# Gate tables on ScalarE and VectorE: products of the one-hot tables moved, second selection summed by halves

### Which function is being tuned?

```python
s = jnp.einsum('thpd,hpkd->thpk', q, sub_keys).astype(f32)
top_s, top_i = lax.top_k(s, K)                                   # first selection, K = 16
cand_s = (top_s[:, :, 0, :, None] + top_s[:, :, 1, None, :]).reshape(T, H, K * K)
cand_i = (top_i[:, :, 0, :, None] * PEER_KEYS + top_i[:, :, 1, None, :]).reshape(T, H, K * K)
best_s, best_pos = lax.top_k(cand_s, K)                          # second selection
expert_idx = jnp.take_along_axis(cand_i, best_pos, axis=-1)
gate = jax.nn.softmax(best_s, axis=-1)
...
act = jnp.einsum('td,ted->te', x_blk, u[i_blk]).astype(f32)
hid = jax.nn.gelu(act, approximate=False) * g_blk
return jnp.einsum('te,ted->td', hid.astype(v.dtype), v[i_blk])
```

### What was edited?

ScalarE now multiplies the high parts, token by token, with the gate as a per-partition scale read in f32 (`gf`, which replaces `gr`); VectorE multiplies the low parts one loop step after it built the one-hot tables. In the second selection ScalarE first spreads the positions over the 16 places (`oh16`), VectorE compares in place, and the sum over 16 places is taken in four halving additions in place of one reduction.

```diff
@@ second_dve
         def equal(w):
-            dve.wait_ge(s_sec, n0 + 53)
+            dve.wait_ge(s_secx, 3 * tc + 1 + w)
...
-            dve.tensor_tensor(oh16[:, w, :].rearrange("p (s a) -> p s a", a=16),
-                              baf[:, w, :].unsqueeze(2).to_broadcast([128, 128, 16]),
-                              iob[:, :].unsqueeze(1).to_broadcast([128, 128, 16]), ALU.is_equal).then_inc(s_sec, 1)
+            o3 = oh16[:, w, :].rearrange("p (s a) -> p s a", a=16)
+            dve.tensor_tensor(o3, o3, iob[:, :].unsqueeze(1).to_broadcast([128, 128, 16]), ALU.is_equal).then_inc(s_sec, 1)
...
-        def total(w):
-            dve.wait_ge(s_sec, n0 + (55, 57)[w])
-            dve.tensor_reduce(slot[:, k2, w, :], oh16[:, w, :].rearrange("p (s a) -> p s a", a=16), AX.X,
-                              ALU.add).then_inc(s_sec, 1)
+        def total(w, k):
+            o3, n = oh16[:, w, :].rearrange("p (s a) -> p s a", a=16), 8 >> k
+            dve.wait_ge(s_sec, n0 + (57 if k == 0 else 56 + 2 * k + w))
+            out = o3[:, :, 0:n] if n > 1 else slot[:, k2, w, :].unsqueeze(2)
+            dve.tensor_tensor(out, o3[:, :, 0:n], o3[:, :, n:2 * n], ALU.add).then_inc(s_sec, 1)
...
         elif part == 10:
-            total(0)
-            total(1)
+            for k in range(4):
+                for w in range(2):
+                    total(w, k)
@@ gate_pe
         if j == 0:
-            pe.wait_ge(s_oh, 4 * k + 4)
+            pe.wait_ge(s_oh, 3 * k + 3)
@@ up_act
         for m in range(128):
             if m < 127:
                 split_hi(act, W_U + m + 4)
+            if m in EXPS:
+                act.wait_ge(s_sec, SEC_N * EXPS[m] + 53)
+                for w in range(2):
+                    act.activation(oh16[:, w, :].rearrange("p (s a) -> p s a", a=16),
+                                   baf[:, w, :].unsqueeze(2).to_broadcast([128, 128, 16]), ACT.Copy).then_inc(s_secx, 1)
             act.wait_ge(s_wuse, W_U + m + 1)
...
             act.activation(gl[:, m % NL, :], ps[B_U[m]][:, SP:T], ACT.Gelu).then_inc(s_gl, 1)
...
+            if m in GATE:
+                gate_high_act(act, GATE[m])
             if m in GMUL:
                 gate_copy(act, 2 * GMUL[m])
                 gate_copy(act, 2 * GMUL[m] + 1)
...
-                if tc > 1:
-                    act.wait_ge(s_iob, tc + 1)
-                act.activation(gr[:, :], ps[gate_bank(tc)][:, 256:384], ACT.Copy).then_inc(s_it, 1)
+                act.activation(gf[:, ts], ps[gate_bank(tc)][:, 256:384], ACT.Copy).then_inc(s_it, 1)
@@ up_dve
             if m - 1 in TURN:
                 gate_parts_dve(dve, TURN[m - 1])
+            if m - 1 in GATE:
+                gate_low_dve(dve, GATE[m - 1])
             if m in GATE:
...
                 hot = oh[k % 2]
                 for o, w in ((hot[2], 1), (hot[0], 0)):
-                    dve.tensor_tensor(o, iota2[:, :, :].unsqueeze(1).to_broadcast([128, 4, 128, 2]), of_slot(iT[:, w, :]),
+                    dve.tensor_tensor(o, iota2[:, :, :].unsqueeze(1).to_broadcast([128, 4, 128, 2]), of_group(iT[:, w, :], k),
                                       ALU.is_equal).then_inc(s_oh, 1)
-                dve.wait_ge(s_oh, 4 * k + 1)
-                dve.tensor_tensor(hot[1], hot[2], of_slot(gT[:, 0, :]), ALU.mult).then_inc(s_oh, 1)
-                dve.wait_ge(s_oh, 4 * k + 3)
-                dve.tensor_tensor(hot[2], hot[2], of_slot(gT[:, 1, :]), ALU.mult).then_inc(s_oh, 1)
...
+    def gate_high_act(act, k):
+        hot = oh[k % 2]
+        act.wait_ge(s_oh, 3 * k + 1)
+        for j in range(8):
+            t = 8 * k + j
+            o = act.activation(hot[1][:, j // 2, :, j % 2], hot[2][:, j // 2, :, j % 2], ACT.Copy, scale=gf[:, t:t + 1])
+        o.then_inc(s_it, 1)
+
+    def gate_low_dve(dve, k):
+        low = oh[k % 2][2]
+        dve.wait_ge(s_it, 9 + k + 1)
+        dve.tensor_tensor(low, low, of_group(gT[:, 1, :], k), ALU.mult).then_inc(s_oh, 1)
```

More of the change, by code:

```diff
@@ L170, in build_program @@
     gT = sb("gT", [128, 2, ND], F16, scope=turned)
-    gr = sb("gr", [128, 128], scope=turned)
+    gf = sb("gf", [128, ND], scope=turned)
     iota2 = sb("iota2", [128, 128, 2], F16, scope=turned)
     oha = sb("oh", [128, 3, 4, 128, 2], F16, scope=turned)
-    rest = sb("rest", [128, max(4, 4 * NR + 6 * ND - 2 * ND - 128 - 128 - 3 * 512)], scope=turned)
+    rest = sb("rest", [128, max(4, 4 * NR + 6 * ND - 3 * ND - 128 - 3 * 512)], scope=turned)
     top = ExitStack()
@@ L1711, in build_program @@
         DOT.setdefault(46 + _k * 81 // SP, []).append(_k)
-    SEC_N = 62
+    SEC_N = 68
     def second_dve(dve, tc, part):
@@ L1781, in second_dve @@
         elif part == 10:
-            total(0)
-            total(1)
+            for k in range(4):
+                for w in range(2):
+                    total(w, k)
         elif part == 11:
-            dve.wait_ge(s_secx, tc + 1)
+            dve.wait_ge(s_secx, 3 * tc + 3)
             dve.tensor_reduce(den[:, :], g3, AX.X, ALU.add).then_inc(s_sec, 1)
-            dve.wait_ge(s_sec, n0 + 60)
+            dve.wait_ge(s_sec, n0 + 66)
             dve.reciprocal(den[:, :], den[:, :]).then_inc(s_sec, 1)
-            dve.wait_ge(s_sec, n0 + 61)
+            dve.wait_ge(s_sec, n0 + 67)
             full = den[:, :].unsqueeze(2).to_broadcast([128, 8, 16])
@@ L1927, in up_dve @@
                     dve.wait_ge(s_gm, 8 * (k - 1))
-                def of_slot(row):
-                    return row[:, 8 * k:8 * k + 8].rearrange("p (c t) -> p c t", t=2).unsqueeze(2).to_broadcast(
-                        [128, 4, 128, 2])
                 hot = oh[k % 2]
                 for o, w in ((hot[2], 1), (hot[0], 0)):
-                    dve.tensor_tensor(o, iota2[:, :, :].unsqueeze(1).to_broadcast([128, 4, 128, 2]), of_slot(iT[:, w, :]),
+                    dve.tensor_tensor(o, iota2[:, :, :].unsqueeze(1).to_broadcast([128, 4, 128, 2]), of_group(iT[:, w, :], k),
                                       ALU.is_equal).then_inc(s_oh, 1)
-                dve.wait_ge(s_oh, 4 * k + 1)
-                dve.tensor_tensor(hot[1], hot[2], of_slot(gT[:, 0, :]), ALU.mult).then_inc(s_oh, 1)
-                dve.wait_ge(s_oh, 4 * k + 3)
-                dve.tensor_tensor(hot[2], hot[2], of_slot(gT[:, 1, :]), ALU.mult).then_inc(s_oh, 1)
             for k in DOT.get(m, ()):
@@ L1949, in up_dve, with of_group @@
                 h_mul(dve, m - 125)
+    def of_group(row, k):
+        return row[:, 8 * k:8 * k + 8].rearrange("p (c t) -> p c t", t=2).unsqueeze(2).to_broadcast([128, 4, 128, 2])
+    def gate_high_act(act, k):
[9 more added lines that the diff above has]
+        dve.tensor_tensor(low, low, of_group(gT[:, 1, :], k), ALU.mult).then_inc(s_oh, 1)
     def gate_parts_dve(dve, tc):
@@ L1956, in gate_parts_dve @@
         dve.wait_ge(s_it, 3 * tc)
-        dve.tensor_tensor(gT[:, 1, ts], gr[:, :], gT[:, 0, ts], ALU.subtract).then_inc(s_iob, 1)
+        dve.tensor_tensor(gT[:, 1, ts], gf[:, ts], gT[:, 0, ts], ALU.subtract).then_inc(s_iob, 1)
     def fetch_pool(pool, k):
```

### What does the profiler show before the change?

One profiled execution on the slowest core, in us unless ns is written; L12 is line 12 of the kernel. 1 busy time (PEld: TensorE's weight loads), 2 busy tenths in 40 slices (PEclk: granted clock), 3 DMA queues, 4 the chain that ended last, 5 costly groups with the idle time before them and its releaser, 6 DMA issues.

```text
span 2526.8 us, 35751 instructions
## 1 busy us (share of the span) xinstructions
PE 2516.0 (100%) x13652; PEld 2191.4 (87%) x13652; DVE 1609.6 (64%) x3032; ACT 1035.0 (41%) x1624; POOL 1001.8 (40%) x548
## 2 busy tenths in 40 slices
PE   9999999999999999999999999999999999999999
PEld 7789899999999988888888888888889877988888
DVE  5746989899999978888888656610216275730112
ACT  6634344444444433333333534522324365532332
POOL 3323344545555523333332044444442424254442
PEclk9999999999999999999999999999999999999999
DMA  4413255689999999999999332223322322232231
GB/s 139 142 59 119 90 156 163 216 286 372 390 397 397 327 328 339 360 349 352 354 347 342 128 117 84 92 96 97 100 93 75 125 84 74 69 117 94 99 100 59
DMA packets 193482, 488.08 MB, mean 193 GB/s; under 512 B 18560, under 2 KB 84256, under 8 KB 193056
## 3 DMA queue, kind: packets, MB, share of 16 engines
q1 hardware_dynamic: 156304, 351.49, 41.5%
q0 software_dynamic: 36864, 134.23, 14.2%
q10 hardware_dynamic: 144, 0.07, 0.0%
HBM read 442.71 MB, written 42.88 MB: 192 GB/s over the span
## 4 chain that ended last, share of the span: by engine, by line
PE 95%; ACT 1%; DVE 1%; POOL 1%; DMA 1%; issue 0%; SPq 0%; ACTq 0%; DVEq 0%; POOLq 0%
PE ps L314 30%; PE ps L316 30%; PE ps L315 30%; PE ps L1817 2%; PE ps L2838 1%; PE ps L2935 1%; PE ps L1627 1%; PE ps L2898 1%; POOL wl L303 1%; DMA wraw<-in_w_in 1%; PE ps L528 0%; ACT wh L295 0%; POOL Xl L587 0%; PE ps L2323 0%; DVE tmpb L1204 0%
## 5 line engine op out<-in xcount | busy, mean ns | idle before, releaser
L295 ACT ACTIVATE wh<-wraw 128x1024 fp32r<-128x1024 f32 x483 | 509.8, 1059 | 1178.7 <-PE ps L316 1165.3
L303 POOL TENSOR_TENSOR wl<-wraw,wh 128x1024 fp32r<-128x1024 f32 x252 | 615.0, 2447 | 929.5 <-ACT wh L295 819.2
L314 PE MATMUL ps<-Xh,wh 128*128 128x512 f32 (+2 forms) x2328 | 826.3, 355 | 2.7 <-DVE wl L1309 0.8
L316 PE MATMUL ps<-Xh,wl 128*128 128x512 f32 (+2 forms) x2328 | 814.5, 350 | 0.0
L315 PE MATMUL ps<-Xl,wh 128*128 128x512 f32 (+2 forms) x2328 | 814.4, 350 | 0.0
L314 PEld LDWEIGHTS ps<-Xh,wh 128*128 128x128 f32 x2328 | 438.4, 188 | 45.5 <-issue 6.1
L316 PEld LDWEIGHTS ps<-Xh,wl 128*128 128x128 f32 x2328 | 438.3, 188 | 38.4
L315 PEld LDWEIGHTS ps<-Xl,wh 128*128 128x128 f32 x2328 | 438.8, 188 | 36.1 <-issue 0.2
L303 DVE TENSOR_TENSOR wl<-wraw,wh 128x1024 fp32r<-128x1024 f32 x231 | 282.6, 1224 | 79.8 <-ACT wh L295 79.1
L314 PE MATMUL ps<-wh,Hh 128*128 128x512 f32 x768 | 299.0, 389 | 0.0
L316 PE MATMUL ps<-wh,Hl 128*128 128x512 f32 x768 | 298.8, 389 | 0.0
(11 more groups left out here) (336 smaller groups left out, 3012.5 us busy)
## 6 DMA issues: line engine op xcount, KB each, us to landing
wraw<-in_uT SPq DMA_DIRECT2D x128, 512.0 KB, 5.9
wraw<-in_v SPq DMA_DIRECT2D x128, 512.0 KB, 5.9
wraw<-in_up SPq DMA_DIRECT2D x128, 512.0 KB, 3.4
gA_scratch<-gl SPq DMA_DIRECT2D x122, 192.0 KB, 7.0
gl<-gA_scratch SPq DMA_DIRECT2D x122, 192.0 KB, 6.2
gG_scratch<-gbuf SPq DMA_DIRECT2D x64, 256.0 KB, 8.7
lg<-gG_scratch SPq DMA_DIRECT2D x64, 256.0 KB, 6.3
wraw<-in_w_q SPq DMA_DIRECT2D x24, 512.0 KB, 3.5
```

The source lines that it names most:

```text
L295: act.activation(wh[:, n % 4, :], wraw[:, n % 4, :], ACT.Copy).then_inc(s_wh, 1)
L303: pool.tensor_tensor(wl[:, n % 4, :], wraw[:, n % 4, :], wh[:, n % 4, :].bitcast(F32), ALU.subtract).then_inc(s_wl, 1)
L314: pe.matmul(o, ah, bh, start=start, stop=False)
L316: return pe.matmul(o, al, bh, start=False, stop=stop)
```

### What were the times without the change?

| | us |
|---|---|
| median of 3 runs | 2528.64 |
| the profiled execution, its own time | 2528.59 |
| its span | 2526.8 |
| TensorE busy | 2516.0 |
| VectorE busy | 1609.6 |
| ScalarE busy | 1035.0 |
| one tile of the up stage without gate matmuls, from one `wh` split to the next | 4.16 |
| one tile of the up stage with 16 gate matmuls | 5.16 |
| VectorE's dot products in the up stage, 128, mean of one | 1.22 |

### What was predicted before the run?

TensorE, never idle in the up stage, was taken as the bound; the ScalarE-VectorE loop needs 390 us against its 355, up to +35, some of it slack or closer products, so likeliest +29: 2558 us, range 2528 to 2574.

### Faster or slower?

The kernel now needs 1.1% more time.

| | before | after |
|---|---|---|
| median, us | 2529.47 (2528.29 to 2529.77, 5 runs) | 2556.56 (2555.97 to 2557.33, 5 runs) |
| span of the profiled execution, us | 2526.8 | 2555.2 |

The changed kernel is slower by 27.1 us: ratio 1.0109, 95% interval 1.0095 to 1.0123. Predicted were 2558 us.

A forecast was written before the change was run, and what follows sets the result against it.

The forecast's parts named there:

- That nothing could be gained: Up stage: TensorE is busy 60.00 of 60.00 us, so relieving VectorE (57.36) can hardly lower the time; faster got 0.04.
- The length of the products: ScalarE, gate groups: eight scaled products take about 2.4 us, one about 0.29 and the last 0.39.
- The length of the loop: ScalarE and VectorE, low part to low part: 9.9 us over two tiles against TensorE's 9.32, 6.0 over one against 5.16.
- The sum: Gate groups: about 26 gaps of two tiles and 22 of one take 390 us where TensorE takes 355.
- The bound named: Whole kernel: TensorE waits for the low products, up to +35 us; +29 us in the likeliest case.
- slack at the start: Gate groups: part of the +35 us may be slack at the start; no separate size given, likeliest total +29 us.
- closer products: ScalarE: products may run closer than the early row, lowering the +35 us; no separate size given.
- The chances: Whole kernel's time: faster 0.04, same 0.26, slower 0.70.
- The rival: ScalarE: products at 0.155 us, eight in 1.5, loops 9.0 and 5.1, time stays 2528.6 us; no own chance, same time 0.26.

### Why was the prediction right?

The main cause of the slowdown, 2529.5 to 2556.6 us: ScalarE's eight scaled products of a gate group (2.50 us) were put ahead of its next weight split, and the low product on VectorE behind that split. ScalarE and VectorE then hand the work to and fro in a loop of up to 16.19 us for three tiles, and TensorE, which needs 14.48 us for them, waits for the low products: 35 waits, 21.6 us idle in the trace. TensorE is no link of that loop: of the chain of work that ended last it has 18 of 373 us in the stretch with the gate groups, where before it had all. With the eight products made shorter (plain copies, 1.75 us) the kernel took 2530.6 us; with 1.19 us more of them it took 2612.1; with the same eight moved behind the split, 2540.5. With TensorE's gate matmuls and ScalarE's copies of their results one step later, more of these copies stood between the products and the split: the loop became 17.14 us for three tiles and the kernel took 2579.3 us.

- **That nothing could be gained.** Predicted because TensorE was busy for 60.00 of 60.00 us in the gate stretch, while VectorE's 57.36 held up nothing. Right: VectorE became 44.6 us lighter and the kernel 27 us slower. With the second selection's part of the change alone, the kernel took 2528.96 us against 2528.77, though its two spreads keep ScalarE busy for 3.8 us each time (1.89 us one).
- **The length of the products.** Estimated at 2.4 us from an earlier run of four instructions with a per-partition bias (1.26 us for four). Measured 2.50, at 0.30 us from start to start; one takes 429 ns, and without the scale 338. The Trainium skill, page "ScalarE: Activation LUTs", section "What ACT_TABLE_LOAD costs", gives 93 ns for each per-partition operand of an activation and an overlap of 93 ns between two; the trace agrees with the first (429 - 338 = 91), but the products overlap by about 0.13 us (0.43 - 0.30). By that page's figures one such product is an estimated 386 ns (186 + 93 + 128 x 0.833), 43 less than measured on this 16-bit input with a stride of two elements, so there the measurement decides.
- **The length of the loop.** Predicted 6.0 us over a gap of one tile and 9.9 over two, against TensorE's 5.16 and 9.32. Measured from VectorE's split to its next: 5.90 over one; over two, 10.29 where two dot products stand in the step without a group (726.76 to 737.05), and 9.15 with one (759.14 to 768.29). 12 of these 25 steps have two, so a gap of two takes 9.15 + 0.48 x 1.14 = 9.7 in the mean, 0.2 less than predicted.
- **The sum.** The bound named was +35 us, from about 26 gaps of two tiles and 22 of one. The kernel has 47 gaps, 25 and 22; the predicted loops over them give 25 x 9.9 + 22 x 6.0 = 379.5 us against TensorE's 346.5, +33. Measured from the first group's tables to the last's: 371.8 us, +25.3, and +26.4 between the first and the last gate matmul. So most of what was missing to the bound is the loops being 0.1 to 0.2 us shorter than predicted. The 6 us that the prediction took off its bound had other reasons (slack at the start, closer products) and no row behind their size. The products ran no closer but slightly longer; that +29 came within 2 us of the 27.1 measured is in this part luck.
- **The chances.** 0.70 was given to slower and 0.26 to the same time. The time rose by 1.1%, clear of its interval and less than 2%.
- **The rival.** If the products ran at 0.155 us each, like plain copies from PSUM, the loop was to fall under TensorE's beat and the time to stay at 2528.6 us. The condition was false (0.30), the consequence was right in kind: with plain copies in place of the products the kernel took 2530.6 us. But even those ran at 0.20 us on this input, not 0.155.
- **Left open.** What the delayed low product costs alone is at the edge of what was measured: with VectorE doing both products and the low one a step later, the ratio was 1.0008, interval 0.9999 to 1.0018. No run has ScalarE's products without the delay. Of the 28.4 us by which the span grew, 1.6 were lost ahead of the first gate matmul; 0.9 of them are there already in the matmuls before the up stage (302.6 us against 301.7), and no run shows why.

### What carries over to other kernels?

Before moving work from a busy engine to an idle one, look whether the busy one holds anybody up, and which instruction stands behind the new work in the idle engine's order: here ScalarE, busy for 43% of the gate stretch, had room for 120 us of work, but not ahead of its weight split. Where two engines wait for each other in turn, add the links of one whole round and compare the sum with the beat of the engine that sets the time; the busy share of neither says it. If the work must move, put it behind the instruction that others wait for (here 16 us better), and look what else of the new order lands ahead of that instruction: here a pair of copies cost 0.95 us a round.

### What did the runs show that was not expected?

The clock. While TensorE waited more, its granted clock fell in some windows. Windows of 20 us of the kernel with twelve products a group, in which TensorE waits up to 2.0 us ahead of every group's gate matmuls:

```profile
720.00:740.00 20.00, 15.37 (x111) 14.50 (x110) 14.39 (x22) 14.45 (x36) 6.67 (x5) 1.00 0.89 319
...
760.00:780.00 20.00, 17.81 (x115) 17.23 (x114) 14.39 (x22) 13.63 (x36) 7.84 (x7) 0.91 0.94 317
```

Six of its 22 windows from 520 to 960 us have a mean of 0.91, between the levels 1.2 and 2.4 GHz. In the changed kernel, whose waits are 0.8 us at most, all windows stand at 1.00, with TensorE busy 56 to 58 of 60 us. A mean of 0.91 over 20 us is an estimated 1.8 us of work less than at full clock: 10.8 us at most for the six, beside 66.2 us of waits. In the kernel with the gate matmuls and the copies a step later the clock was 0.91 to 0.96 in five windows, an estimated 7 us; with 39.5 us of waits and 22 x 0.16 of overlap that makes 50, of 50.5 measured. This is an account of where TensorE's time went, and not a second cause. The twelve-product kernel grew by 1.16 us a group, which the four added products (1.19 us) explain alone. So the slower clock seems to have filled time in which TensorE would have waited; that is argued, as no run held the clock up.

The compare. In the second selection VectorE's compare went from 2284 ns to 1222 ns when its first operand was no longer one value broadcast over the innermost 16 places but a full table. The Trainium skill, page "VectorE: DVE Perf Modes", section "What auto-detection actually checks", says that the faster mode of a two-operand instruction needs every tensor to be 16-bit with a step of plus or minus one; this trace agrees, as before the change one operand had a step of zero.
